# A decoder trunk with PEER retrieval: query chunks, picks and the order of row buffers rearranged

**Profile.** The page is one execution under the profiler, slowest core; times in us unless marked ns, Lnnn a source line. Parts: engine busy times, 40 slices in busy tenths (PEclk is TensorE's granted clock), DMA queues, the critical chain, the costliest instruction groups (busy, mean ns, idle before and its releaser), DMA issues.

```text
span 1765.1 us, 17211 instructions
## 1 busy us (share of the span) xinstructions
PE 1478.8 (84%) x5752; PEld 879.5 (50%) x5752; DVE 1286.6 (73%) x2991; ACT 545.6 (31%) x1255; POOL 508.0 (29%) x556
## 2 busy tenths in 40 slices
PE   2999999987777878778889999999877777777787
PEld 2999976532333333233378998665333333333333
DVE  7898877577677676676579885876767766776755
ACT  3565432222222223222246663322222222222222
POOL 0000023343343334334200000334433334333330
PEclk8999999999898999999999999999999999999999
DMA  9777799999999999999967766999999999999995
GB/s 387 270 269 253 271 414 421 421 421 421 422 421 422 421 421 421 421 421 421 421 226 264 249 211 206 421 421 416 421 421 421 421 422 421 421 421 422 422 421 219
DMA packets 102616, 663.19 MB, mean 376 GB/s; under 512 B 11776, under 2 KB 11904, under 8 KB 31488
## 3 DMA queue, kind: packets, MB, share of 16 engines
q0 software_dynamic: 79488, 578.85, 79.8%
q1 hardware_dynamic: 23040, 83.26, 13.6%
HBM read 661.01 MB, written 1.05 MB: 375 GB/s over the span
## 4 chain that ended last, share of the span: by engine, by line
PE 43%; DMA 42%; DVE 11%; ACT 2%; issue 2%; SPq 1%; DVEq 0%; ACTq 0%
DMA big<-pairs,big 25%; PE yac L782 18%; DMA late<-pairs,big 16%; PE acc L478 7%; PE acc L724 6%; PE pg L478 5%; DVE big L1364 2%; PE acc L648 1%; DVE big L1181 1%; DVE late L1364 1%; DVE big L1247 1%; DVE wsp L457 1%; DMA big<-ada 1%; DVE big L1246 1%; PE yac L772 1%
## 5 line engine op out<-in xcount | busy, mean ns | idle before, releaser
L782 PE MATMUL yac<-big 128*128 128x512 f32 x1136 | 550.5, 636 | 136.6 <-ACT big L995 136.6
L782 PE MATMUL yac<-late,big 128*128 128x512 f32 x912 | 432.4, 624 | 90.0 <-ACT big L995 88.5
L782 PEld LDWEIGHTS yac<-big 128*128 128x128 f32 x1136 | 224.3, 202 | 446.8 <-issue 259.0
L1564 POOL DMA_INDIRECT big<-pairs,big x284 | 270.1, 951 | 455.8 <-PE yac L782 394.0
L782 PEld LDWEIGHTS yac<-late,big 128*128 128x128 f32 x912 | 178.2, 200 | 333.7 <-issue 206.6
L1564 POOL DMA_INDIRECT late<-pairs,big x228 | 216.2, 948 | 397.0 <-PE yac L782 305.9
L1364 DVE CUSTOM_DVE_ANT_0 big<-big,acc 128x1024 f32<-128x1024 f32 x148 | 179.4, 1220 | 109.9 <-DMA big<-pairs,big 109.4
L995 ACT ACTIVATE big<-con,big 128x128 f32<-128x128 f32 x512 | 164.7, 390 | 234.1 <-DVE big L1379 232.3
L986 ACT ACTIVATE big<-big 128x4 f32<-128x4 f32 (+1 forms) x138 | 28.3, 205 | 645.0 <-DVE big L1364 644.8
L1364 DVE CUSTOM_DVE_ANT_0 big<-big,pg 128x1024 f32<-128x1024 f32 x136 | 163.8, 1219 | 74.7 <-DMA big<-pairs,big 74.3
L1364 DVE CUSTOM_DVE_ANT_0 late<-late,pg 128x1024 f32<-128x1024 f32 x120 | 144.5, 1219 | 66.6 <-DMA late<-pairs,big 66.1
(11 more groups left out here) (151 smaller groups left out, 1184.4 us busy)
## 6 DMA issues: line engine op xcount, KB each, us to landing
raw<-stream SPq DMA_DIRECT2D x114, 512.0 KB
big<-ada_pairs POOLq DMA_DIRECT2D x40, 1024.0 KB, 7.6
big<-stream SPq DMA_DIRECT2D x18, 512.0 KB, 7.7
big<-ada SPq DMA_DIRECT2D x16, 512.0 KB, 13.7
big<-pairs,big POOLq DMA_INDIRECT x284
late<-pairs,big POOLq DMA_INDIRECT x228
big<-subkeys SPq DMA_DIRECT2D x2, 1024.0 KB, 13.2
x<-xT SPq DMA_DIRECT2D x1, 1024.0 KB, 10.5
```

Source lines behind the costliest of these rows:

```text
L782: mm = pe.matmul(yac[:, 2 * t + w, :], diag(n), row(L, n)[:, D + w * 512:D + (w + 1) * 512], start=(n % (SLOTS // TT) == 0), stop=(n % (SL ...
L1564: g.indirect_dma_start(row(L, n), None, pairs, bass.IndirectOffsetOnAxis(ap=col(Q_IDX + n).bitcast(U32), axis=0)).then_inc(row_in[SLOT_OF[ ...
```

**Starting point.**

- median of 3 runs: 1768.2 us (1766.89 to 1768.32)
- profiled execution: 1766.89 us, its span 1765.1 us
- busy: TensorE / VectorE / ScalarE / GpSimd: 84% / 73% / 31% / 29%
- mean granted clock: 0.952
- HBM read: 661.01 MB, 375 GB/s over the span
- chain that ended last: PE 43%, DMA 42%, DVE 11%, ACT 2%, issue 2%

**Task.**

```python
def peer_ffn(h, w_q, sub_keys, u, v):
    q = (h @ w_q).reshape(B, S, PEER_HEADS, 2, PEER_HALF)
    sk = jnp.einsum('bshpd,hpnd->bshpn', q, sub_keys).astype(jnp.float32)
    top_s, top_i = lax.top_k(sk, PEER_TOPK)
    ...
    best_s, best_pos = lax.top_k(cand_s, PEER_TOPK)
    expert_idx = jnp.take_along_axis(cand_i, best_pos, axis=-1)
    gates = jax.nn.softmax(best_s, axis=-1)
    def chunk(args):
        hc, ic, gc = args
        act = jax.nn.gelu(jnp.einsum('tkd,td->tk', jnp.take(u, ic, axis=0), hc), approximate=False)
        return jnp.einsum('tk,tkd->td', gc * act, jnp.take(v, ic, axis=0))
```

**Modification.** Buffers 6 and 7 join the first round of row buffers, as picks 10 and 11, where before picks 10 to 17 used again the buffers of picks 0 to 7; buffers 4 and 5 come in at picks 26 and 27. All 16 query chunks now run before the fifth group of picks: the first four groups stand behind chunks 7, 9, 11 and 13, and the second transpose of h2 follows chunk 15. ScalarE has the gelus of these groups behind the stores of chunks 6, 8, 10 and 12, and its exponent for unit 1 comes after the last chunk's store. VectorE does the whole top-k of unit 1 ahead of the first dots, and looks three units ahead.

```diff
--- before.py
+++ after.py
@@ -69,11 +69,9 @@
 ADA_UNIT = 13
 H2TOK_WQ = 3
 EXP_WQ = 4
-AHEAD_WQ = 8
-WQ_BEHIND = {0: 8, 1: 9, 2: 10, 3: 11, 4: 12, 5: 13, 6: 14, 7: 15}
-HEAD_BEHIND = {0: 3, 2: 4, 4: 5, 6: 6}
-LAST_WQ = 7
-LOOK = 2
+GELU_WQ = (6, 8, 10, 12)
+PICKS_WQ = (7, 9, 11, 13)
+LOOK = 3
 SA = 4
 AP = 2
 AB = SA // AP
@@ -106,10 +104,11 @@
 RING = 14
 LATE = 6
 RING_BIG = RING - LATE
-OPENING = [8, 9, 10, 11, 12, 13, 2, 3, 0, 1, 8, 9, 10, 11, 12, 13, 2, 3, 6,
-           0, 1, 8, 9, 10, 11, 12, 13, 7, 2, 3, 6, 0]
-TWELVE = [1, 8, 9, 10, 11, 12, 13, 7, 2, 3, 6, 0]
-SLOT_OF = (OPENING + TWELVE + ([4, 5] + TWELVE) * (SLOTS // RING))[:SLOTS]
+FIRST = [8, 9, 10, 11, 12, 13, 2, 3, 0, 1, 6, 7]
+CYCLE = FIRST[:2] + [4, 5] + FIRST[2:]
+BRIDGE = CYCLE[:12] + FIRST[:2] + CYCLE[12:]
+LAST_CYCLE = BRIDGE[2:]
+SLOT_OF = (FIRST * 2 + CYCLE * 8 + BRIDGE + LAST_CYCLE * 8)[:SLOTS]
 USES = [[n for n in range(SLOTS) if SLOT_OF[n] == r] for r in range(RING)]
 DIAGS = 8
 GROUP = 4
@@ -834,31 +833,29 @@
                 ssq(nth(L, 2, 2), N_OUT - 2, KD)
 
                 query_first(L)
-                for c in range(2, AHEAD_WQ):
+                for c in range(2, N_WQ):
                     query_chunk(L, c)
                     if c == 2:
                         head_subkeys(L, 0)
                     elif c == 3:
                         head_subkeys(L, 1)
-                    elif c == 6:
-                        head_subkeys(L, 2)
+                    elif c >= 6 and c % 2 == 0:
+                        head_subkeys(L, c // 2 - 1)
                     if c == H2TOK_WQ:
                         h2_by_tokens(0)
-                for g, (lo, hi) in enumerate(GROUP_OF):
-                    for n in range(lo, hi):
-                        add_pick(L, n)
-                        if n == EARLY:
-                            turn(L, 0, B_YT0)
-                        if n == EARLY + 24:
-                            ssq_half(L, 0)
-                    if g in HEAD_BEHIND:
-                        head_subkeys(L, HEAD_BEHIND[g])
-                    if g in WQ_BEHIND:
-                        query_chunk(L, WQ_BEHIND[g])
-                    if g == LAST_WQ:
-                        head_subkeys(L, 7)
-                        pe.wait_ge(acc_free, nth(L, EVACS, EVACS + 2))
-                        h2_by_tokens(1)
+                    for g, step in enumerate(PICKS_WQ):
+                        if step == c:
+                            for n in range(*GROUP_OF[g]):
+                                add_pick(L, n)
+                head_subkeys(L, 7)
+                pe.wait_ge(acc_free, nth(L, EVACS, EVACS + 2))
+                h2_by_tokens(1)
+                for n in range(GROUP_OF[len(PICKS_WQ)][0], SLOTS):
+                    add_pick(L, n)
+                    if n == EARLY:
+                        turn(L, 0, B_YT0)
+                    if n == EARLY + 24:
+                        ssq_half(L, 0)
                 turn(L, 1, B_YT1)
                 ssq_half(L, 1)
 
@@ -1077,28 +1074,25 @@
                 modulated(L, 1)
                 a.clear()
                 query_first_store(L)
-                for c in range(2, AHEAD_WQ - 1):
+                for c in range(2, N_WQ):
                     query_store(L, c)
                     if c == 2:
                         store_subkeys(L, 0)
                     elif c == 3:
                         store_subkeys(L, 1)
-                    elif c == 6:
-                        store_subkeys(L, 2)
+                    elif c >= 6 and c % 2 == 0:
+                        store_subkeys(L, c // 2 - 1)
                     if c == EXP_WQ:
                         pick_exp(L, 0)
+                    for g, step in enumerate(GELU_WQ):
+                        if step == c:
+                            pick_gelu(L, g)
+                            pick_diag(L, g)
+                store_subkeys(L, 7)
                 for g in range(GROUPS):
-                    pick_gelu(L, g)
-                    pick_diag(L, g)
-                    if g == 0:
-                        query_store(L, AHEAD_WQ - 1)
-                    elif g - 1 in WQ_BEHIND and g - 1 != LAST_WQ:
-                        query_store(L, WQ_BEHIND[g - 1])
-                    if g - 1 in HEAD_BEHIND:
-                        store_subkeys(L, HEAD_BEHIND[g - 1])
-                    if g == LAST_WQ:
-                        query_store(L, N_WQ - 1)
-                        store_subkeys(L, 7)
+                    if g >= len(GELU_WQ):
+                        pick_gelu(L, g)
+                        pick_diag(L, g)
                     if g == EARLY // GROUP - 2:
 
                         act.wait_ge(slot_done, nth(L, SLOTS, SLOTS // TT))
@@ -1473,25 +1467,32 @@
                     ada_next(L, ADA_OUT + N_OUT + n)
                 for u in range(2):
                     scores_in(L, u)
-                    for part in range(4 if u == 0 else 3):
+                    for part in range(4):
                         topk_part(L, u, part)
+                unit_gates(L, 0)
+                for g in range(len(GELU_WQ)):
+                    pick_dots(L, g)
+                    pick_weights(L, g)
+                    if g < 2:
+                        if g == 0:
+                            scores_in(L, 2)
+                        topk_part(L, 2, 2 * g)
+                        topk_part(L, 2, 2 * g + 1)
                 dve.wait_ge(ada_free, nth(L, N_ADA, N_ADA2))
                 d.link(v.tensor_tensor(mod[:, 40:48], mod[:, 40:48], par[:, 40:48], ALU.add))
                 d.clear()
 
                 for u in range(UNITS):
-                    unit_gates(L, u)
+                    if u:
+                        unit_gates(L, u)
                     for q, g in enumerate(g for g in range(GROUPS) if GROUP_OF[g][0] // PICKS == u):
-                        pick_dots(L, g)
-                        if u == 0:
-                            pick_weights(L, g)
-                        if g == 0:
-                            topk_part(L, 1, 3)
+                        if g >= len(GELU_WQ):
+                            pick_dots(L, g)
                         if u + LOOK < UNITS:
                             if q == 0 and u + LOOK < 8:
                                 scores_in(L, u + LOOK)
                             topk_part(L, u + LOOK, q)
-                        if u:
+                        if g >= len(GELU_WQ):
                             pick_weights(L, g)
                         if g == EARLY // GROUP + 2:
                             dve.wait_ge(y0T_done, L + 1)
```

**Forecast.** The DMA engines, at 420 GB/s, were taken to bound the picks; gaps of some 9 and 12 us plus about 4 us made 25 us a layer, 50 for two: 1817 us, 8 in 10 between 1796 and 1834.

**Outcome.** Change in run time: +3.3%.

The kernel after the change takes 1825.8 us (median of 4, 1824.1 to 1826.9) against 1767.6 us before (4 runs beside it): a ratio of 1.0328, 95% interval 1.031 to 1.0347, or 58 us slower. Its profiled span is 1823.9 us, where before's is 1765.1, and the bytes read from HBM are the same 661.01 MB. The start of the first product of layer 1 moves from 900.5 to 928.4 us, so layer 0 gives 27.9 us of the 58.8 and layer 1 the other 30.9.

A forecast was written before the change was run, and what follows sets the result against it.

The forecast's parts named there:

- the two waits of the new buffers: Start of a layer's picks: buffer 6 waits for query chunk 9, buffer 7 for chunk 11; engines empty some 9 and 12 us.
- The DMA engines bound the picks, and nothing behind gives the loss back: First gather to end of picks: DMA busy without a gap at 420 GB/s; later picks at the bandwidth limit in both kernels.
- Pick 10 waits for chunk 9 and pick 11 for chunk 11, and all behind them too: GpSimd's in-order gathers: the eleventh and twelfth wait for chunks done near 274.5 and 289.5 us, holding everything behind them.
- The queue lasts until about 267 us: Start of picks: ten gathers (10.5 MB) and some 2 MB of weights last the DMA engines from 237 to about 267 us.
- the other side: At the engines: more queued than counted covers both waits, earlier top-k smooths the start; about 1765 us; same 0.03, faster 0.03.
- The two gaps: DMA engines at the start of picks: empty for some 9 us until pick 10 and 12 us more until pick 11.
- Buffers 4 and 5 and the late exponent: Picks 26 and 27 wait for the second transpose, unit 1's exponent holds group 4's dots: about 4 us more.
- The sum of 25 us a layer: Each layer's picks: gaps of some 9 and 12 us plus about 4 us more; 50 us for two layers.
- VectorE's top-k moved forward: VectorE's earlier top-k: claimed to lie off the path that sets the time; no size given.
- TensorE's work, "which is only put in another order": TensorE's reordered work: claimed to lie off the path that sets the time; no size given.

**Why the prediction was right.**

It forecast 1817 us (1796 to 1834), a loss of 50 us from DMA engines that run dry at the start of each layer's picks; measured were 1825.8 us, a loss of 58. A pick is one gather of 1 MB into one of 14 row buffers; four picks make a group, and TensorE's add of a pick frees its buffer. TensorE's other work in this stretch is the 16 query chunks, each pair with the scores of a head. ScalarE's exponent of a unit (16 picks) has to come before VectorE's dot products of that unit, and these before TensorE's adds. The forecast's main step, the two waits of the new buffers, was right; one thing that it put off the path, the order of TensorE's work, was not.

The main cause is that the stretch in which query chunks and picks share TensorE no longer keeps the gathers supplied with free buffers, while the gathers are what bounds the kernel. Three things make it up. The order of TensorE's and ScalarE's work, two chunks between groups and all 16 ahead of the fifth group, put alone into the kernel before (with the exponent of unit 1 early), took 1791.7 us against 1768.2 (1.0136, interval 1.0119 to 1.0153). With VectorE's part of the change as well it was 1793.3. The exponent of unit 1 behind the last chunk brought that to 1812.0, and the new buffer order to the 1825.8 of the whole change. They are not independent: the buffers cost 26.3 us where the exponent was early and 13.8 where it was late. The windows show one gap hiding another: from 300 to 315 us the kernel after, behind its two gaps, moves 421 to 428 GB/s, and with the old buffers, where these gaps are gone, it moves 283 to 377. With the old buffers, one chunk for each group, which is nearly the order of before again, and the exponents of units 1 and 2 early, the loss was gone (1767.4 us, ratio 1.0000, interval 0.9991 to 1.001). How the 23.5 us of TensorE's order divide between the two chunks from group to group and the last chunks ahead of group 4 was not run apart; the missing bytes of layer 0 put 7.3 us on the first and 5.1 on the second.

Point by point:

- *The DMA engines bound the picks, and nothing behind gives the loss back.* Right. The kernel after moves 421 GB/s from 500 to 915 us, before 420 GB/s from 400 to 886, and the bytes are the same. What the windows of the kernel after lack in bytes at the start of layer 0 is its loss there, within 2 us (29.6 and 27.9); in five variants that lost between 5 and 26 us a layer the two agreed within about 1 us.
- *Pick 10 waits for chunk 9 and pick 11 for chunk 11, and all behind them too, as GpSimd issues in order.* Right, also in its moments: estimated for 274.5 and 289.5 us, measured at 274.30 and 288.96. Pick 12, whose buffer had long been free, went out at 290.20. DMA: Bandwidth & Descriptors of the Trainium skill, section Anatomy of one DMA — SWDGE (gpsimd) path, says that the wait for a semaphore is the issuing sequencer's and not the DMA engine's; the trace agrees, with 0.01 of DMA share from 270 to 275 us.
- *The queue lasts until about 267 us.* Right: the window from 265 to 270 moved 136 GB/s, a third of the rate. This was the step on which the other side hung, a backlog that covers both waits; the backlog was as long as counted and covered neither. The two gaps were forecast at 9 and 12 us, and the bytes missing from 265 to 300 us make 22.5.
- *Buffers 4 and 5 and the late exponent cost 4 us more.* The mechanism was right and the term too small: the bytes missing from 330 to 360 us make 7.1 us, and those of the same stretch in layer 1 make 9. The sum of 25 us a layer was therefore short of the 27.9 and 30.9 that the two layers lost. With the exponent alone moved early, where TensorE was idle only 0.6 us ahead of group 4 and kept its full clock, the stretch from 330 to 360 us lacked 4.0 us; the late exponent with what follows it is the other 3.1. A part of that, not measured apart, can be the clock, which the forecast did not count: TensorE had stood idle 8.9 us, its granted clock had fallen to 0.50 (1.2 GHz), and the first half of group 4 took 6.57 us against 3.60 at full clock.
- *VectorE's top-k moved forward is off the path.* Right as far as it was run, with the old buffers and the early exponent: with and without it the ratios to the kernel before were 1.0147 and 1.0136, inside each other's intervals.
- *TensorE's work, "which is only put in another order", lies off the path.* Wrong. That order alone cost the kernel before 23.5 us. The prediction put most of the loss on the waits of two buffers, yet with the old buffers the kernel still lost 44.7 us: the order of chunks freed buffers too late from 275 us on, and with the late exponent it left the DMA engines nearly empty from 320 to 335 us. That the number came out near all the same is in part luck: in the whole change the two early gaps hide this cost, as the gathers move 421 GB/s from 300 to 330 us. The waits that the trace of one kernel shows in full (22 us a layer) are more than what removing them gives (7 us a layer, or 13 with the exponent early).

**To carry to other kernels.**

Where transfers bound a stage, the engine that frees their buffers has to free them at the rate at which they land: a group of four picks lands in 10 us, so with 14.7 us from group to group (TensorE's order of after in the kernel before, 10 buffers then in use) the gathers fell to 326 GB/s 40 us after the first one, though TensorE was busy without a gap. In a queue issued in order, a buffer with a long wait must not come early, and a small operation on a third engine (an exponent of 0.3 us) that stands behind a long sequence can hold the whole ring: moved early, with the old buffers, it gave 18.7 us. The price of all gaps of such a ring together can be counted by the bytes that the windows lack; what removing one of them gives is known only from a run without it.

**What the runs showed of the hardware.**

- A busy DMA share is not the full rate when few gathers are queued: with TensorE's order alone the share was 0.93 from 275 to 285 us and the engines moved 326 GB/s; with the old buffers, 0.88 and 320. The bytes give a loss of 2.2 us for the first of these stretches; the share, against 1.01, gives 0.8.
- A gather on an empty queue takes much longer than its share of the stream: pick 11, issued at 288.96 us, let VectorE start 5.7 us later, while the next came 3.3 us behind it and the three after that every 2.5 us. DMA: Bandwidth & Descriptors of the Trainium skill, section Bandwidth, has 6.15 us of DMA time for a transfer of 1 MB; here the whole way from issue to VectorE's start, with the next gather issued 1.2 us behind, was shorter, and the measurement decides for this gather.
- TensorE's granted clock fell from 1.00 to 0.50 (2.4 to 1.2 GHz) while TensorE stood idle for 8.2 us (0.64 in the window from 290 to 295, 0.50 from 295 to 300), and group 2 behind it took 9.5 us where group 1 took 6.9. TensorE: Matmul & The Clock Gate of the Trainium skill, section What's actually happening, has 1.2 GHz for the idle array; the trace agrees, with 0.50.
- Two changes of the activation table around the exponent took 1.28 us each, and the exponent between them started 0.02 us after the end of the first.
